# 16x16 diagonal blocks of a triangular inverse by substitution on VectorE instead of doubling products on TensorE

### What does this kernel compute?

```python
kk = jnp.einsum('nbhtk,nbhsk->nbhts', kc, kc)
a_mat = jnp.where(strict, bc[..., :, None] * kk * dec, 0.0)
rhs = jnp.concatenate([kc * (bc * jnp.exp(gc))[..., None], vc * bc[..., None]], axis=-1)
sol = lax.linalg.triangular_solve(a_mat, rhs, left_side=True, lower=True, unit_diagonal=True)
```

### What was edited?

VectorE first inverts all 16x16 diagonal blocks by forward substitution. For this SyncE writes the diagonal blocks of AT_ to a scratch tensor in memory (pieces of 16 floats) and reads each of the 8 block rows back, broadcast over 16 partitions, into B_, which takes the room of e0 and m0. Fifteen steps of a multiply and a reduction follow; two masked copies and two transposes give Y_ and X_. Levels 0, 1 and 2 of the products go; level 3 stays; level 4, like the attention level of 32, is made of products of 32 columns, with tile_position naming the part of the array in level 4. The turn is reordered: Gq, Gk, GR, the first half of Gv, KT and KK come earlier, the projection Z comes right before level 3, and the splits 7 and 8 change places with the work around them.

```diff
         wab = sb("wab", KD, 8)
 
         H = {n: sb("h_" + n, HALF) for n in
-             ("kh", "cum", "qh", "zh", "v", "d0", "d1", "e0", "e1", "m0", "m1", "att", "qe", "kl", "o", "lf")}
+             ("kh", "cum", "qh", "zh", "v", "d0", "d1", "e1", "m1", "att", "qe", "kl", "o", "lf")}
+        EM = sb("h_e0m0", 2, HALF)
+        H["e0"], H["m0"] = EM[:, 0, :], EM[:, 1, :]
+        B_ = EM[:].rearrange("p g n -> p (g n)")
         SH = sb("SH", NC + 1, P)
...
         VN = sb("VN", 2, P)
+        XC, XM = (VN[:, i, :].rearrange("p (c i) -> p c i", i=BLK) for i in range(2))
...
@@ -325,6 +333,17 @@
                         t.wait("wlo", b)
                         t.hold()
                         load(head, b)
+                    t.wait("at", NG)
+                    t.hold()
+                    for b in range(P // BLK):
+                        sp.dma_start(a["diag"][b].rearrange("(c k i) -> k c i", k=BLK, i=BLK),
+                                     c4(AT_[b * BLK:(b + 1) * BLK])[:, :, b * BLK:(b + 1) * BLK])\
+                            .then_inc(S.sem["diagw"], 16)
+                    t.wait("diagw", 16 * (P // BLK))
+                    t.hold()
+                    for b in range(P // BLK):
+                        sp.dma_start(B_[b * BLK:(b + 1) * BLK], a["diag"][b].partition_broadcast(BLK))\
+                            .then_inc(S.sem["diagr"], 16)
                     t.wait("wlo", 8)
                     t.hold()
...
                     use(LN_EXP)
-                    for g in range(NG):
-                        t.wait("pNH", g + 1)
-                        t.done(A(gs(H["kh"], g), bank_at[("NH", g)][:], ACT.Ln, scale=1.0 / P, bias=col(COL_EPS)), "lnh")
-                    for g in range(NG):
-                        t.wait("pKT", g + 1)
-                        t.done(A(gs(KSQ, g), bank_at[("KT", g)][:], ACT.Square), "ksq")
                     t.wait("kss", 2)
                     t.done(A(KN[:, K_HR], KN[:, K_SS], ACT.Ln, bias=col(COL_EPS4)), "kln")
                     t.wait("kln", 1)
                     t.done(A(KN[:, K_HR], KN[:, K_HR], ACT.Exp, scale=0.5, bias=col(COL_HALF)), "khr")
+                    for g in range(NG):
+                        t.wait("pNH", g + 1)
+                        t.done(A(gs(H["kh"], g), bank_at[("NH", g)][:], ACT.Ln, scale=1.0 / P, bias=col(COL_EPS)), "lnh")
                     for g in range(NG):
                         t.wait("lnh", g + 1)
                         t.done(A(gs(H["kh"], g), gs(H["kh"], g), ACT.Exp, scale=-0.5), "rh")
                     use(TANH_EXP)
                     copies(1, "rawv", raw["v"][:, HALO + GRP:HALO + HALF], bank_at[("Gv", 1)][:], need="pGV")
                     first_tap(2)
-                    for l in range(4):
-                        solve_out(l)
+                    split(7)
                     t.wait("conv", 9)
                     t.done(A(tmp["v"], conv["v"], ACT.Tanh, scale=0.5), "thc")
+                    project_out("Z", "thZ", H["lf"], ACT.Tanh, scale=0.5)
+                    solve_out(3)
+                    split(8)
                     solve_out(4)
-                    split(8)
                     solve_out(5)
                     project_out("WT", "nw", NW, scale=-1.0)
                     t.wait("kw", 3)
+                    t.wait("zh", 2)
                     for c in range(NC):
                         t.wait("pVN", c + 1)
...
                     level(0)
                     split(3)
                     level(1)
-                    for g in range(NG):
-                        silu(g, "zh", H["zh"], H["lf"], "Z")
                     level(2)
                     split(4)
                     level(3)
...
@@ -785,6 +801,13 @@
                     split(5)
                     for j in range(1, TAPS):
                         conv_tap(0, j)
+                    conv_silu(0)
+                    for j in range(1, TAPS):
+                        conv_tap(1, j)
+                    for g in range(NG):
+                        t.wait("egr", g + 1)
+                        t.done(V.tensor_tensor(c4(gs(DM, g)), c4(bank_at[("GR", g)][:]), per_chunk(GC[:, KGC], g),
+                                               ALU.subtract), "dm")
...
+                    conv_silu(1)
...
                     split(6)
-                    conv_silu(0)
...
-                    conv_silu(1)
-                    split(7)
-                    for g in range(NG):
-                        t.done(V.tensor_copy(c4(gs(Y_, g)), over_chunks(ident)), "eye")
+                    t.done(V.memset(Y_[:], 0.0), "eye")
+                    t.done(V.tensor_copy(XC, cst[:, C_UNIT:C_UNIT + BLK].unsqueeze(1).to_broadcast([P, NC, BLK])), "xc")
...
                     t.wait("kw", 4)
                     for g in range(NG):
...
                             last = V.scalar_tensor_tensor(ck(AT_, c), ck(bank_at[("KK", g)], c % CPG), KN[:, K_NW, c:c + 1],
                                                           ck(DECT, c), ALU.mult, ALU.mult)
                         t.done(last, "at")
-                        t.wait("eye", g + 1)
-                        t.wait("at", g + 1)
+                    for g in range(NG):
+                        t.wait("pKT", g + 1)
+                        kt = c4(bank_at[("KT", g)][:])
+                        t.done(V.tensor_tensor(c4(gs(RK, g)), kt, per_chunk(GC[:, KEG], g), ALU.mult), "rk")
+                        t.done(V.tensor_tensor(c4(gs(KDEC, g)), kt, per_chunk(GC[:, KKD], g), ALU.mult), "kdec")
+                    for j in range(1, TAPS):
+                        conv_tap(2, j)
+                    t.wait("diagr", 16 * P // BLK)
+                    bv = B_[:].rearrange("p (c n) -> p c n", c=NC)
+                    t.done(V.memset(bv[:, :, 0:BLK * BLK:BLK + 1], 1.0), "ones")
+                    t.wait("ones", 1)
+                    t.wait("xc", 1)
+                    for i in range(1, BLK):
+                        if i > 1:
+                            t.wait("sr", i - 1)
+                        t.done(V.tensor_tensor(XM[:, :, 0:i + 1], XC[:, :, 0:i + 1], bv[:, :, i:(i + 1) * BLK:BLK],
+                                               ALU.mult), "sm")
+                        t.wait("sm", i)
+                        t.done(V.tensor_reduce(XC[:, :, i], XM[:, :, 0:i + 1], AX.X, ALU.add), "sr")
+                    t.wait("sr", BLK - 1)
+                    t.wait("eye", 1)
+                    mk = msk[:, M_BLK:M_BLK + P].rearrange("p (b i) -> p b i", i=BLK).unsqueeze(1)\
+                        .to_broadcast([P, CPG, P // BLK, BLK])
+                    for g in range(NG):
                         t.hold()
-                        t.done(merge(V, Y_, g, 0, True, half_data(gs(AT_, g), 1, True)), "xy")
+                        t.done(V.copy_predicated(gs(Y_, g).rearrange("p (c b i) -> p c b i", c=CPG, i=BLK), mk,
+                                                 XC[:, g * CPG:(g + 1) * CPG].unsqueeze(2)
+                                                 .to_broadcast([P, CPG, P // BLK, BLK])), "xy")
                         t.wait("xy", g + 1)
                         t.done(V.transpose(gs(X_, g), gs(Y_, g)), "yt")
-                    for l in range(6):
-                        solve_merge(l)
-                        if l < 3:
-                            conv_tap(2, l + 1)
-                        if l == 3:
-                            conv_silu(2)
-                            t.hold()
-                            for i, n_ in enumerate("qkv"):
-                                V.tensor_copy(HALOS[:, bass.ds(head, 1), i, :].rearrange("p h n -> p (h n)"),
-                                              raw[n_][:, HALF:HALF + HALO])
-                        if l == 4:
-                            split(8)
-                            for g in range(NG):
-                                t.wait("pVT", g + 1)
-                                t.wait("khr", 1)
-                                t.done(V.tensor_tensor(c4(gs(RV, g)), c4(bank_at[("VT", g)][:]),
-                                                       per_chunk(KN[:, K_HR], g), ALU.mult), "rv")
-                            for g in range(NG):
-                                t.wait("pQK", g + 1)
-                                t.done(V.tensor_tensor(gs(QKD, g), bank_at[("QK", g)][:], gs(DECT, g), ALU.mult), "qkd")
+                    conv_silu(2)
+                    for g in range(NG):
+                        silu(g, "zh", H["zh"], H["lf"], "Z")
+                    solve_merge(3)
+                    for g in range(NG):
+                        t.wait("pQK", g + 1)
+                        t.done(V.tensor_tensor(gs(QKD, g), bank_at[("QK", g)][:], gs(DECT, g), ALU.mult), "qkd")
+                    split(7)
+                    solve_merge(4)
+                    t.hold()
+                    for i, n_ in enumerate("qkv"):
+                        V.tensor_copy(HALOS[:, bass.ds(head, 1), i, :].rearrange("p h n -> p (h n)"),
```

(136 more changed lines are left out.)

9 lines of the change are left out of this document (removed).

### Where does the old version spend its time?

One profiled execution on the slowest core, in us unless ns is written; L12 is line 12 of the kernel. 1 busy time (PEld: TensorE's weight loads), 2 busy tenths in 40 slices (PEclk: granted clock), 3 DMA queues, 4 the chain that ended last, 5 costly groups with the idle time before them and its releaser, 6 DMA issues. The chain is left out here.

```text
span 2416.5 us, 37410 instructions
## 1 busy us (share of the span) xinstructions
PE 2153.3 (89%) x11546; PEld 1749.1 (72%) x11546; DVE 1531.0 (63%) x2561; ACT 1135.2 (47%) x1829; POOL 380.2 (16%) x364
## 2 busy tenths in 40 slices
PE   5999999999979999999999599956999999999940
PEld 4887888878858878878788388845777776676630
DVE  5574666646665746666466366775777767666647
ACT  5454444444454444444444322313666655555546
POOL 0201102011002011020010000002333322232210
PEclk9999999999989999999999799977999999999975
DMA  3101101011021011010110444425999999999959
GB/s 111 42 27 44 37 18 53 18 41 39 22 90 39 27 36 38 24 45 27 36 44 9 169 161 144 148 104 228 361 368 357 359 371 359 357 356 348 346 222 369
DMA packets 96412, 362.33 MB, mean 150 GB/s; under 512 B 18480, under 2 KB 34992, under 8 KB 71728
## 3 DMA queue, kind: packets, MB, share of 16 engines
q1 hardware_dynamic: 68656, 293.59, 33.5%
q0 software_dynamic: 20736, 41.99, 4.5%
q10 hardware_dynamic: 6912, 25.17, 2.6%
HBM read 327.12 MB, written 67.11 MB: 163 GB/s over the span
## 5 line engine op out<-in xcount | busy, mean ns | idle before, releaser
L907 PE MATMUL ps<-hT_hi,W_hi 128*128 128x512 f32 x1024 | 417.5, 408 | 15.1 <-issue 15.1
L909 PE MATMUL ps<-hT_hi,W_lo 128*128 128x512 f32 x1024 | 403.4, 394 | 3.3 <-issue 3.2
L908 PE MATMUL ps<-hT_lo,W_hi 128*128 128x512 f32 x1024 | 401.8, 392 | 0.0
L1761 DVE TENSOR_TENSOR e_w_lo<-e_wgu,e_w_hi 128x1024 fp32r<-128x1024 f32 x192 | 229.6, 1222 | 143.8 <-ACT e_w_hi L1707 137.5
L1707 ACT ACTIVATE e_w_hi<-e_wgu 128x1024 fp32r<-128x1024 f32 x192 | 197.2, 1056 | 192.2 <-DMA e_wgu<-in_w_up 122.6
L1824 PE MATMUL e_gu<-e_w_hi,e_x_hi 128*128 128x512 f32 x512 | 227.8, 445 | 9.0 <-DVE e_x_lo L1768 9.0
L907 PEld LDWEIGHTS ps<-hT_hi,W_hi 128*128 128x128 f32 x1024 | 194.6, 190 | 53.6 <-issue 20.0
L909 PEld LDWEIGHTS ps<-hT_hi,W_lo 128*128 128x128 f32 x1024 | 193.8, 189 | 47.7 <-issue 6.6
L908 PEld LDWEIGHTS ps<-hT_lo,W_hi 128*128 128x128 f32 x1024 | 194.9, 190 | 34.2
L1826 PE MATMUL e_gu<-e_w_hi,e_x_lo 128*128 128x512 f32 x512 | 202.6, 396 | 0.0
L1825 PE MATMUL e_gu<-e_w_lo,e_x_hi 128*128 128x512 f32 x512 | 201.4, 393 | 0.0
(11 more groups left out here) (366 smaller groups left out, 4330.4 us busy)
## 6 DMA issues: line engine op xcount, KB each, us to landing
e_wgu<-in_w_gate SPq DMA_DIRECT2D x48, 1024.0 KB, 9.1
e_wgu<-in_w_up SPq DMA_DIRECT2D x48, 1024.0 KB, 20.9
e_wd<-in_w_down SPq DMA_DIRECT2D x48, 1024.0 KB, 15.8
W<-in_w_proj SPq DMA_DIRECT2D x65, 512.0 KB, 3.6
k_wgu<-in_w_gate SPq DMA_DIRECT2D x16, 1024.0 KB, 8.9
k_wgu<-in_w_up SPq DMA_DIRECT2D x16, 1024.0 KB, 20.8
k_wd<-in_w_down SPq DMA_DIRECT2D x16, 1024.0 KB, 15.5
c_y<-tmp_y SPq DMA_DIRECT2D x16, 1024.0 KB, 14.9
```

The lines of the kernel that those rows point to most:

```text
L907: mm(out, l_hi, r_hi, start=(k == 0), stop=False)
L908: mm(out, l_hi, r_lo, start=False, stop=False)
L909: return mm(out, l_lo, r_hi, start=False, stop=(k == KD - 1))
L1761: V.tensor_tensor(by_gate(part_of(w_lo, q)), raw_part(i, q), by_gate(part_of(w_hi, q)).bitcast(F32), ALU.subtract).then_inc(E["wlo"], 1)
```

### What were the times without the change?

| | before |
|---|---|
| median of three runs | 2415.83 us (2412.49 to 2416.3) |
| profiled execution, time / span | 2418.17 us / 2416.5 us |
| PE busy | 2153.3 us, 89% |
| PEld busy (weight loads) | 1749.1 us, 72% |
| DVE busy | 1531.0 us, 63% |
| ACT busy | 1135.2 us, 47% |
| POOL busy | 380.2 us, 16% |
| PE granted clock over the core's span | 0.954 |
| L693, VectorE's split of W, 128x1024 | 1.21 us at least, 1.22 us in the median |
| L450, ScalarE's split of W, 128x1024 | 1.06 us in the median |
| L737, silu of a conv output on VectorE | 1.21 us |
| L486 and L483, copy of 128x512 by ScalarE | 0.60 us |

### What did the forecast say?

TensorE was taken to bound every turn. From the end of QK or Z to level 5, 22.0 us became about 21.4; eight times 0.6 us is 5 us, giving 2411 us, range 2365 to 2458.

### What happened to the run time?

The kernel now needs 2.6% more time.

The kernel with the change takes 2478.53 us (median of four runs, 2476.67 to 2479.24) against 2416.07 us before, measured beside it: a ratio of 1.0256, 95% interval 1.0236 to 1.0276. It is 2.6% slower. The profiled execution has a span of 2477.6 us with a granted TensorE clock of 0.913, against 0.954 before. Nearly all of the loss lies in the trunk, the part that walks over the heads: its last norm product (L1134 before, L1189 after) starts at 1339.9 us before and at 1398.5 us after, 58.6 us later. In what follows, the recurrence is the loop over the chunks that starts right behind the solve.

The account below looks back on a forecast made before the run.

Parts of the forecast that it names:

- What the removed levels are worth: In each turn's solve: three levels fewer save 13.4 us of TensorE time, 107 us over eight turns if nothing else entered.
- First new wait, the substitution: Ahead of level 3: memory round trip and 30 dependent VectorE steps (8 us) start the solve about 6 us late.
- The danger that was named for the slower side: Block transfer through memory takes 22 us rather than 12: chain starts 6 us later still, time about 2460 us; slower 0.41.
- Second new wait, the weights: At level 4: weights load only after split(7), so X comes about 11 us after X of level 3, 7 us later than before.
- The sum up to level 5: From the end of QK or Z to level 5: 22.0 us before, about 5.7 + 4.3 + 11.4 = 21.4 us after.
- Everything behind level 5: From level 5 to the recurrence: given no term of its own; the forecast's sum stops at level 5.
- the 32-column products of level 4: In level 4 of the solve: left even, with no gain or loss counted.

### Why was the prediction wrong?

The prediction said 2411 us (2365 to 2458), slightly faster; the kernel took 2478.53 us against 2416.07 before. The main cause of the loss is that two new waits of TensorE in each turn, 57.8 and 64.5 us in all, and a fall of its clock to half speed in and behind them, about 6 us per turn up to the recurrence (the loop over the chunks behind the solve), outweigh the three removed levels of 13.4 us per turn. The waits had been foreseen, if a little short; the clock had not.

**What the removed levels are worth: about right.** They were put at 13.4 us a turn, 107 us in all. With 12 of the 15 substitution steps left out, split(7) moved ahead (so that neither long wait is left) and level 4 made of 128-column products, the trunk ended at 1246.7 us against 1339.9 us before, 93 us earlier. A wait of 1.44 us per turn ahead of level 5, 11.5 us in all, is new and of about the size of the rest; no run took it away.

**First new wait, the substitution: right in kind, 1.7 us short.** The solve was to start about 6 us late in each turn. It starts 7.4 us late in the second turn. The 30 dependent VectorE steps with their memset take 8.9 us from 312.42 us on; they had been put at 8. The round trip of the diagonal blocks through memory takes 16 us, from 296.2 to 312.4 us, and not the 12 that were assumed. But the v taps, the part of the convolution that VectorE does ahead of the chain, end at 311.72 us, so only 0.7 us of it shows. With three substitution steps in place of fifteen this wait fell from 57.8 to 2.2 us in all. The danger that was named for the slower side, a slow transfer, was not what made the kernel slower.

**Second new wait, the weights: right in kind, 1.4 us short.** It was read from the order of the programs: split(7) on VectorE frees the weight buffer W only behind the merges of level 3, and ScalarE splits the new weights before it copies the products of level 4. X, the second product of a level, was to start at level 4 11 us after X of level 3; it starts 12.4 us after (326.54 to 338.94 us), with 8.2 us of it idle. Where unneeded products kept the clock up, it was 11.4 us, so about 1 us of the 1.4 is the clock. With split(7) alone moved ahead of level 3, the kernel took 2403.37 us, 75 us less, 0.5% faster than the kernel before (0.9948, 0.9929 to 0.9967).

**The sum up to level 5: wrong by 4.5 us a turn.** It was to be 21.4 us from the end of the projection Z to level 5, and is 25.9: 7.4 of wait, 6.1 for level 3 and 12.4 up to level 5, where 5.7, 4.3 and 11.4 had stood. Level 3 was sized at the speed of the old trace. There a run of 16 records of 128-column products takes 2.02 us, here 3.78 us, because the granted clock falls to 0.50 in the idle time ahead of it (0.65 in the mean of the wait, 0.58 in level 3).

**Everything behind level 5: taken as unchanged, and 3.8 us a turn longer.** Level 5 and the products WT behind it took 6.50 us up to the recurrence; they take 10.33 us, at 1.2 GHz. Together the two misses are 8.3 us in this turn, 66 us if it stands for all eight, which is about the distance from 2411 to 2478 us. By the turn in which the clock was kept up, 6.3 us of the 8.3 are the clock, and most of the rest is the 1.7 us of the first wait.

**The step that failed: idle time of TensorE was priced as idle time alone.** The forecast put about 13 us of idle time (6 and 7) into each turn, into a stretch that had run at full clock, and let every product behind it run at its old speed. That the clock made these products slow is shown by filling the two waits with unneeded products: what stands behind them started hardly earlier (level 3 came 7.3 us after Z, not 7.4), the time fell by 26 us to 2452.09 us, and the one turn in which the clock held at 1.00 to the end went from Z to the recurrence in 29.9 us instead of 36.2. The Trainium skill, "TensorE: Matmul & The Clock Gate", section "HAM oscillation — how this bites in real kernels", describes this pattern for products that wait for a DMA: short groups of them with waits between, after each of which the next group starts at the low clock. The trace agrees, for waits on VectorE and ScalarE: level 3 started at half clock in all eight turns, and time at half clock in the trunk rose from 41 to 253 us.

**A second source of the low clock, not foreseen at all: the 32-column products of level 4.** They were taken to cost as much as the ones they replace. They are cheaper by themselves, 0.69 us for 32 records where 16 records of 128 columns took 2.0 us. But they leave TensorE nearly idle while ScalarE and VectorE pass the blocks on: with both long waits taken away it worked 0.9 us of the 2.8 us ahead of X of level 4. The clock still fell to 0.50 there, and the stretch from X of level 4 to the recurrence took 12.9 us. With 128-column products in their place it took 9.9 us at 1.00 in all turns but the first, and the trunk ended 33 us earlier. With the first wait in place and the weights early, going back to 128 columns brought the kernel from 2403.37 to 2384.49 us, 1.4% faster than the kernel before. Whether the small part of the array in use or the gaps between such short products bring the clock down was not separated.

### What carries over to other kernels?

A change that takes work from a busy TensorE and puts a wait in its place has to be priced twice: the idle time, and the products behind it at half clock until the clock is back. Ahead of such a change, follow each single buffer to the step that frees it; one call of split moved by a few lines was worth 75 us here. A smaller product is no gain where the engines between two products set the pace: the kernel with the wider ones, most of whose work was needless, was 19 us faster.

### What did the runs show of the hardware?

- Unneeded work can save time: 15 products of 128x512 in two waits of each turn made the kernel 26 us faster, since the granted clock stayed at 1.00 up to the X products of level 4 in all eight turns.
- Without any wait of more than 1.5 us in the solve, a stretch of 32-column products was followed by 12.9 us at 1.2 GHz; with 128-column products in their place the clock stayed at 2.4 GHz in seven of eight turns.
- Dependent VectorE steps on 128 partitions in float32 took 0.19 us at 16 columns and 0.37 us at 128 columns for a multiply, and 0.17 to 0.29 us for the reduction to 8, with about 0.04 us between two of them.
